# Three seven-product units in each gate/up chunk, with the closing sums behind the next chunk's first split

## What was changed

A chunk holds three units (row pairs 2, 3 and 4) where it held two. The order of the groups is new: four gate groups, unit 0, a gate and an up group, unit 1, one up group, unit 2, three up groups. The copy of Q1, the closing sums and the silu of chunk n move from the end of chunk n to behind the first split of chunk n + 1; the turning of the quads on ScalarE moves behind that chunk's second split. `shares`, which the closing sums write, moves to the address of `col_sum`. The token sums made once in the first chunk cover three units.

```diff
--- before.py
+++ after.py
@@ -42,10 +42,10 @@
 FC = F // COLS
 DC = D // COLS
 
-GATE_UNITS = 2
+GATE_UNITS = 3
 GATE_PAIR = 2
-CHUNK = ([("gate", j) for j in (0, 1, 4, 5)] + [("unit", 0)] + [("gate", j) for j in (6, 7)] + [("up", 0)] + [("unit", 1)]
-         + [("up", j) for j in (1, 4, 5, 6, 7)])
+CHUNK = ([("gate", j) for j in (0, 1, 5, 6)] + [("unit", 0), ("gate", 7), ("up", 0), ("unit", 1), ("up", 1), ("unit", 2)]
+         + [("up", j) for j in (5, 6, 7)])
 UNITS = ((7, 7), (7, 8))
 GATE_TOTAL = GATE_UNITS * (FC - 1)
 GATE_STEPS = 5 * (FC - 1)
@@ -286,7 +286,8 @@
         x_sum = at("x_sum", [P, 3, GATE_UNITS, P], consts, plus=4 * P)
         x_sum_lo = at("x_sum_lo", [P, 3, GATE_UNITS, P], consts, plus=4 * P, dt=F32R)
         x_sum_hi = at("x_sum_hi", [P, 3, GATE_UNITS, P], consts, plus=4 * P + 12 * P * GATE_UNITS, dt=F32R)
-        shares = at("shares", [P, TB, COLS], consts, plus=4 * P + 24 * P * GATE_UNITS)
+        shares = at("shares", [P, TB, COLS], col_sum)
+        dump_at = at("dump_at", [P, TB, COLS], consts, plus=4 * P + 12 * COLS)
         xl_sum = at("xl_sum", [P, KD, S], xl)
         hl_sum = at("hl_sum", [P, KF, S], arena, plus=KF * S * 4)
         token_scale = sb("token_scale", [P, S])
@@ -483,7 +484,7 @@
                 stored(nc.scalar, "pv", 1)
             for tb in range(TB):
                 dump = (silu[:, tb, :] if f == 0 else psT[:, tb * COLS:(tb + 1) * COLS] if f == 2 or c == DC - 1
-                        else shares[:, tb, :])
+                        else dump_at[:, tb, :])
                 nc.scalar.activation(dump, x[:, tb, c * COLS:(c + 1) * COLS], ACT.Square,
                                      accum_out=squares[:, tb, c:c + 1]).then_inc(square_ready, 1)
 
@@ -714,6 +715,12 @@
                     last = nc.scalar.activation(silu[:, tb, :], psA[:, tb, :], ACT.Silu, scale=rstd[:, 2 * f, tb:tb + 1])
                 last.then_inc(silu_ready, 1)
 
+            def copy_share(n):
+
+                nc.scalar.wait_ge(quads_stored, n * 64 + 64 * f * FC)
+                nc.scalar.wait_ge(unit_used, n * GATE_UNITS + FIRST_UNIT[f])
+                nc.scalar.copy(silu[:, 0, :], Q1).then_inc(share_copied, 1)
+
             def turned_hi(n):
 
                 nc.scalar.wait_ge(quads_landed, n * 16 + 16 * (f * FC + 1))
@@ -728,24 +735,22 @@
                     first_act(j)
                     if j == GD + SLOTS - 1:
                         silu_gate(0)
-                    if j == PER - 2:
+                    if j == PER - 1:
                         halves_hi(xh, xl_sum, x_sum_hi, x_sum, GATE_PAIR // 2, sum_number(f))
 
             def chunk(n):
                 for kind, j, g in chunk_items():
                     split_hi(base, n, PER, g)
+                    if g == 0 and not (isinstance(n, int) and n == 1):
+                        copy_share(n - 1)
+                        silu_gate(n - 1)
+                    if g == 1 and not (isinstance(n, int) and n == 1):
+                        turned_hi(n - 2)
                     if kind == "unit":
                         unit = FIRST_UNIT[f] - GATE_UNITS + j
                         nc.scalar.wait_ge(col_step, n * (4 * GATE_UNITS) + (4 * unit + 2))
                         split_hi(base, n, PER, g + 1)
                         unit_hi(n, unit)
-                    if g == PER - 2:
-
-                        nc.scalar.wait_ge(quads_stored, n * 64 + 64 * f * FC)
-                        nc.scalar.wait_ge(unit_used, n * GATE_UNITS + FIRST_UNIT[f])
-                        nc.scalar.copy(silu[:, 0, :], Q1).then_inc(share_copied, 1)
-                silu_gate(n)
-                turned_hi(n - 1)
             first_chunk()
             chunk(1)
             with nc.scalar.Fori(2, FC) as n:
@@ -760,6 +765,11 @@
                     split_hi(down, 0, 0, g + 1)
                     unit_hi(0, unit, col_raw)
                     unit += 1
+                if i == 0:
+                    copy_share(FC - 1)
+                    silu_gate(FC - 1)
+                if i == 1:
+                    turned_hi(FC - 2)
                 if i == GD + SLOTS:
                     turned_hi(FC - 1)
                 if i - 2 in SUMS_AT:
@@ -814,7 +824,7 @@
         def batch(b, f):
 
             if f is None:
-                return 2, slice(0, 2)
+                return GATE_UNITS, slice(0, GATE_UNITS)
             n = min(2, max(UNITS[f]) - 2 * b)
             return n, slice(2 * b, 2 * b + n)
 
@@ -943,11 +953,9 @@
                     if j >= SLOTS:
                         split_lo(base, 0, PER, j)
                     first_dve(j)
-                    if j == PER - 3:
+                    if j == PER - 2:
                         nc.vector.wait_ge(group_used, base + GD + GATE_PAIR + GATE_UNITS)
                         halves_dve(xh, xl, xl_sum, x_sum, GATE_PAIR // 2, sum_number(f))
-                    if j == PER - 1:
-                        halves_lo(xh, xl, xl_sum, x_sum_lo, x_sum_hi, x_sum, GATE_PAIR // 2, sum_number(f))
 
             def chunk(n):
                 for kind, j, g in chunk_items():
@@ -961,12 +969,14 @@
                             turn_quads(n - 1)
                     else:
                         split_lo(base, n, PER, g)
+                    if g == 0 and not (isinstance(n, int) and n == 1):
+                        close_gate(n - 1)
                     if g == 1 and not (isinstance(n, int) and n == 1):
                         turned_lo(n - 2)
+                    if g == 1 and isinstance(n, int) and n == 1:
+                        halves_lo(xh, xl, xl_sum, x_sum_lo, x_sum_hi, x_sum, GATE_PAIR // 2, sum_number(f))
                     if g == SLOTS - 1:
                         gate_up(n - 1)
-                    if g == PER - 2:
-                        close_gate(n)
             first_chunk()
             chunk(1)
             with nc.vector.Fori(2, FC) as n:
@@ -985,6 +995,8 @@
                     unit += 1
                 else:
                     split_lo(down, 0, 0, g)
+                if i == 0:
+                    close_gate(FC - 1)
                 if i == 1:
                     turned_lo(FC - 2)
                 if i == SLOTS - 1:
@@ -1090,11 +1102,12 @@
             def chunk(n):
 
                 nc.tensor.wait_ge(silu_ready, n + f * FC)
+                first_up = next(j for kind, j in CHUNK if kind == "up")
                 for i, (kind, j, g) in enumerate(chunk_items()):
                     if kind == "gate":
                         project_tokens(psA, xh, xl, base, n, PER, g, j * KT, i == 0, False)
                     elif kind == "up":
-                        project_tokens(psB, xh, xl, base, n, PER, g, j * KT, j == 0, j == GD - 1, open_half=0)
+                        project_tokens(psB, xh, xl, base, n, PER, g, j * KT, j == first_up, j == GD - 1, open_half=0)
                     else:
                         if j == 0:
                             nc.tensor.wait_ge(act_ready, n + f * FC)
```

## What the kernel has to compute

```python
def swiglu(x, w_gate, w_up, w_down):
    return (jax.nn.silu(x @ w_gate) * (x @ w_up)) @ w_down

def reference(x, ...):
    h = x
    for l in range(DEPTH):
        h = h + 0.5 * swiglu(rms_norm(h, ffn1_norm[l]), ffn1_w_gate[l], ffn1_w_up[l], ffn1_w_down[l])
        ...  # w_in projection, attention and RWKV-7 time mixing, w_out projection
        h = h + 0.5 * swiglu(rms_norm(h, ffn2_norm[l]), ffn2_w_gate[l], ffn2_w_up[l], ffn2_w_down[l])
    return rms_norm(h, final_norm)
```

## Where the time went without the edit

| | before |
|---|---|
| three runs, us | 1834.79, 1834.93, 1837.94 (median 1834.93) |
| profiled execution, span, us | 1834.2 |
| TensorE busy | 1819.6 us, 99% |
| VectorE busy | 1505.4 us, 82% |
| ScalarE busy | 995.2 us, 54% |
| DMA, weights, one 512 KB group from issue to landing (gate, up) | 4.5 us, 4.6 us |
| granted TensorE clock, mean | 0.999 |

### One profiled run, no edit

The page is one execution under the profiler, slowest core; times in us unless marked ns, Lnnn a source line. Parts: engine busy times, 40 slices in busy tenths (PEclk is TensorE's granted clock), DMA queues, the critical chain, the costliest instruction groups (busy, mean ns, idle before and its releaser), DMA issues. The chain is left out here.

```text
span 1834.2 us, 29749 instructions
## 1 busy us (share of the span) xinstructions
PE 1819.6 (99%) x10696; PEld 1546.4 (84%) x10696; DVE 1505.4 (82%) x1755; ACT 995.2 (54%) x1181; POOL 11.1 (1%) x23
## 2 busy tenths in 40 slices
PE   9999999999999999999999999999999999999998
PEld 7888888888888888999998878888888888888886
DVE  5888888888988985788867866688888888889996
ACT  7555555545555655754535655545555555555554
POOL 1000000000000000000000000000000000000000
PEclk9999999999999999999999999999999999999999
DMA  7677666777766778564443557677777677676664
GB/s 252 221 219 228 219 216 215 220 229 236 233 202 204 225 224 267 173 184 140 138 116 106 176 171 261 180 232 231 229 224 232 216 227 222 217 240 195 209 208 157
DMA packets 207851, 380.36 MB, mean 207 GB/s; under 512 B 16016, under 2 KB 35728, under 8 KB 207504
## 3 DMA queue, kind: packets, MB, share of 16 engines
q1 hardware_dynamic: 206768, 377.08, 65.7%
q10 hardware_dynamic: 480, 1.97, 0.3%
q0 software_dynamic: 512, 0.06, 0.0%
HBM read 360.19 MB, written 18.87 MB: 207 GB/s over the span
## 5 line engine op out<-in xcount | busy, mean ns | idle before, releaser
L402 ACT CAST whi<-raw 128x1024 fp32r<-128x1024 f32 (+1 forms) x648 | 675.1, 1047 | 700.8 <-DVE raw L1476 189.6
L411 DVE TENSOR_TENSOR wlo<-raw,whi 128x1024 fp32r<-128x1024 f32 (+1 forms) x648 | 771.7, 1212 | 208.4 <-ACT whi L402 194.5
L428 PE MATMUL psA<-whi,xh 128*128 128x512 f32 (+1 forms) x572 | 219.5, 384 | 0.5 <-DVE wlo L411 0.5
L428 PE MATMUL psA<-whi,xl 128*128 128x512 f32 (+1 forms) x572 | 219.2, 383 | 0.0
L428 PE MATMUL psA<-wlo,xh 128*128 128x512 f32 (+1 forms) x572 | 219.1, 383 | 0.0
L428 PE MATMUL psB<-whi,xh 128*128 128x512 f32 x544 | 211.7, 389 | 0.0
L428 PE MATMUL psB<-wlo,xh 128*128 128x512 f32 x544 | 211.6, 389 | 0.0
L428 PE MATMUL psB<-whi,xl 128*128 128x512 f32 x544 | 211.6, 389 | 0.0
L428 PEld LDWEIGHTS psA<-whi,xh 128*128 128x128 f32 x572 | 107.4, 188 | 21.6 <-DVE wlo L411 0.7
L428 PEld LDWEIGHTS psA<-whi,xl 128*128 128x128 f32 x572 | 107.4, 188 | 21.2
L428 PEld LDWEIGHTS psA<-wlo,xh 128*128 128x128 f32 x572 | 107.4, 188 | 21.0
(11 more groups left out here) (520 smaller groups left out, 3447.3 us busy)
## 6 DMA issues: line engine op xcount, KB each, us to landing
raw<-in_ffn_w_gate SPq DMA_DIRECT2D x176, 512.0 KB, 4.5
raw<-in_ffn_w_up SPq DMA_DIRECT2D x176, 512.0 KB, 4.6
raw<-in_ffn_w_down SPq DMA_DIRECT2D x176, 512.0 KB, 4.6
raw<-in_w_in SPq DMA_DIRECT2D x80, 512.0 KB, 3.6
raw<-in_w_out SPq DMA_DIRECT2D x32, 512.0 KB, 4.2
quads_dram<-stage SPq DMA_DIRECT2D x88, 128.0 KB, 4.2
stage<-quads_dram SPq DMA_DIRECT2D x22, 512.0 KB, 4.3
x<-in_x SPq DMA_DIRECT2D x4, 512.0 KB, 7.5
```

Of the source, the lines that this page charges most:

```text
L402: nc.scalar.copy(whi[:, slot, :, 0:ncol], raw[:, slot, :, 0:ncol]).then_inc(hi_ready, 1)
L411: nc.vector.tensor_tensor(wlo[:, slot, :, 0:ncol], raw[:, slot, :, 0:ncol], whi[:, slot, :, 0:ncol].bitcast(F32), ALU.subtract).then_inc(l ...
L428: mm = nc.tensor.matmul(ps[:, tb, 0:ncol], lhs[:, k0 + t, tok], rhs[:, slot, t, 0:ncol], start=(first and t == 0 and p == 0 and tb != open ...
```

## Timing with the edit

Slower: a run takes 2.4% more time than it did.

The changed kernel took 1879.84 us (median of four runs, 1878.4 to 1880.61) against 1835.76 us before (also four runs): ratio 1.024, 95% interval 1.0225 to 1.0254. It is 44 us slower. The forecast was 1857 us, at most 1872 us.

What follows compares the result with a forecast made beforehand. The prediction took TensorE to bound the kernel where the change acts. Its terms, -0.68 + 1.3 + 0.5 = +1.1 us a chunk, +22 us for 20 chunks, gave 1857 us, between 1843 and 1872 us.

Steps and rivals of the forecast that it cites:

- Three products fewer in each of 20 chunks: On TensorE, a third unit takes three products out of each chunk holding units: 0.68 us a chunk, 13.6 us in all.
- The third unit waits for the second one over VectorE: Between second and third unit, 2.65 us of sums and 1.2 us of split exceed one 2.72 us group: about 1.3 us waiting.
- 0.17 us for the last product's end: Ahead of the third unit, the second unit's last product was taken to end some 0.17 us behind its slot.
- VectorE's full queue: At the first unit, with little slack on VectorE and sums behind the moved closing sums: an estimated 0.5 us a chunk.
- VectorE's work, 40.3 us, against 41.5 us: Over one chunk, 4.3 us of new work was to make VectorE hold 40.3 us of 41.5 us.
- The closing sums only move: On VectorE, the closing sums were to change place only, and were not counted among the 4.3 us of new work.
- Behind the last unit there was time enough: At the chunk's end, TensorE was to have three groups, 8.2 us, still to do behind the last unit.
- Net +1.1 us a chunk: Sum over one chunk: -0.68 + 1.3 + 0.5 = +1.1 us, +22 us for 20 chunks.
- the shared buffer makes the wait: Between units, sums and their low part share one buffer, so sums start only when the previous unit's last product is done.
- The durations taken from the rows: VectorE's work for one unit: four sums 2.65 us, two splits 2.27 us, low part of the sums 1.67 us.

## Review

### Why the prediction was wrong

The cause of the loss is VectorE's part in a chunk. Before, VectorE was busy for 35.96 us of a chunk's 42.16 us, and TensorE waited for nothing. With a third unit VectorE is busy for 39.95 us and stands idle for some 4 us more: for a product of TensorE, for a transfer that ScalarE's split has to wait for, and for the silu. That makes 44.2 us, where TensorE's products need 41.48 us. The largest single piece is the one plain group between the second and the third unit. When VectorE was relieved of 1.8 us elsewhere in the chunk, by leaving out most columns of its gate-times-up products, the kernel took 1859.86 us, and a chunk was still 1.71 us longer than its products. When in addition the weight sums got a buffer of their own, so that they did not wait for the unit before, the kernel took 1827.89 us, and its later chunks exactly their 41.48 us (41.66 us in the mean).

- **Three products fewer in each of 20 chunks, 0.68 us a chunk: right.** There are 60 matmuls fewer, and the chunk with both limits lifted is 41.48 us long, 0.68 us under the 42.16 us of before.
- **The third unit waits for the second one over VectorE, 1.3 us: right mechanism, too small.** The sum counted 0.17 us for the last product's end and nothing for handing over. In the trace VectorE starts 0.50 us after the last product's start, of which 0.23 us is a product's own slot. TensorE loses 1.49 us ahead of the unit, and 0.2 us more in the products behind, the first of which follows after 0.34 us and not the usual 0.2267 us: 1.71 us in all, 0.4 us over the estimate.
- **VectorE's full queue costs 0.5 us at the first unit: mis-sized, and by a little the larger error.** The chunk lost 44.17 - 41.48 = 2.69 us; without the 1.71 us that is 1.0 us, twice the estimate. The first unit waits, and the gate group behind it waits again (mostly 0.36 to 0.40 us between two products in place of 0.2267), since VectorE turns (transposes) the gated products of the chunk before ahead of that group's split. The 0.5 us was an estimate with no sum behind it. The prediction set VectorE's work, 40.3 us, against 41.5 us, and did not add the waits in its order. Two of these stand in the trace of before already, for high parts that ScalarE makes: 0.93 us ahead of the closing sums, and 1.01 us behind them, after the silu. In the changed kernel they measure 1.15 and 1.10 us, and the wait for the second unit comes on top.
- **"The closing sums only move": wrong.** With two units in their old order and the rest of the change kept, above all the moved closing, the kernel took 1843.68 us, 8 us more than before. Behind the last unit there was time enough, as the prediction said. But the closing sums and the wait behind them now lie between the next chunk's first split and its first unit, and VectorE comes late to that chunk's units: with two units, the second unit's sums started 9.15 us after the first unit's first product, where it was 7.58 us. The 0.5 us above was to cover the place of the closing sums too. In the whole change, the first chunk with units of either layer, the only one without closing sums ahead of its first unit, shows no wait at that unit or behind it; some other work of VectorE is absent there as well.
- **The sum.** Net +1.1 us a chunk was forecast and +2.01 us measured; over 20 chunks 40 us, and some 3 us more around the first and last chunks of the layers. The range up to 1872 us had room for a VectorE term of double size, 10 us over 20 chunks, but not for the third unit's longer wait, 8 us, and those 3 us besides.
- **That the shared buffer makes the wait: only half of it.** With the sums in their own buffer, and nothing else changed, the kernel took 1862.46 us, 17 us better, where 1.71 us in each of 20 chunks would make 34 us. The third unit's up group is loaded into the slot that the split of the second unit's first group frees; the sums that need it started 5.0 us after that transfer was issued, hardly sooner than behind the second unit's last product. With a second plain group between the two units, and the shared buffer kept, the kernel took 1854.58 us.

The durations taken from the rows held. The Trainium skill ("VectorE: DVE Perf Modes", on the TRN2 errata) gives (N + 151) / 0.96 ns for a float32 sum of two tensors, 691 ns at 512 columns; the trace has 0.68 to 0.70 us for each sum, and agrees. What paces a chain of them is the distance of their starts, 0.61 to 0.73 us.

How the 8 us of the moved closing enter the 44 us was not tried apart with three units; they are probably a part of the 1.0 us that each chunk loses at its first unit and behind it.

### What to carry to other kernels

Before work is moved from a full engine to one that is 85% busy, add to that engine's work in one period the waits that its program order forces on it, as far as the trace of before shows them: an engine that works 40 us and must wait 4 us holds up one that works 41.5 us without a pause. Where a step needs the result of the step before it through another engine, set the whole chain, with handing over, against the work that lies between, and look for a second chain of the same length (here the slot's transfer) before the first one is blamed alone. Two limits of like size hide each other: lift them one by one and together.

### What was not expected

A buffer of its own for the weight sums gave 17 us, and less work for VectorE gave 20 us, but both together gave 52 us. The moved closing, with time to spare behind it on TensorE, cost 8 us. The first product after a wait of TensorE is not followed at the usual distance: 0.34 us in place of 0.2267 us, at a granted clock of 1.00 in the stretch, which adds 0.1 us to each of the gaps looked at here.
